# Six places instead of two for the first pass's weights

### What is the reference?

```python
z = _rmsnorm(x) @ w_in                       # 1024 x 3336 for the branches, 3 x 1024 for the gates
merged = sigmoid(ga) * (ya @ w_br_a) + sigmoid(gb) * (yb @ w_br_b) + sigmoid(gc) * (yc @ w_br_c)
x = x + merged @ w_out
x = x + _peer(_rmsnorm(x), peer_wq, k1, k2, u, v)   # gates * gelu(x . u[experts]), times v[experts]
```

### What does the change do?

In the first pass the 60 loads up to the output projection (16 of the input projection, 12 gate parts, 24 merge units, 8 of the output projection) go round six places: the two of `wbuf` and four in memory of the ring, behind the early gate products. A load waits for the unit six before it. The tables are still loaded behind unit 1, the bias now behind load 11, and the reload of x behind the second merge unit. The loads of the queries and of the later passes use two places as before. Some rare transfers share semaphores, which makes room for four new ones.

```diff
+DEEP = 6
+FIRST = NZ + EARLY + 3 * KC + NO
...
-        w_in = [s["w_in0"], s["w_in1"]]
+        w_in = [s[f"w_in{k}"] for k in range(DEEP)]
...
+        deep = arena[:, NT * ZW + 2048 + EARLY * TOK:NT * ZW + 2048 + EARLY * TOK + (DEEP - 2) * KC * ZC].rearrange("p (k n) -> p k n", k=DEEP - 2)
...
+        def place(k):
+
+            return wbuf[:, k, :] if k < 2 else deep[:, k - 2, :]
+
+        def arrived(n):
+
+            return w_in[n % DEEP], 16 * (n // DEEP + 1)
+
         def unit(p, i):
 
-            return p * UNITS + i + (EARLY if p or i >= NZ else 0)
+            if p == 0 and i < FIRST - EARLY:
+                n = i + (EARLY if i >= NZ else 0)
+                return (*arrived(n), place(n % DEEP))
+            n = p * UNITS + i - (FIRST - EARLY)
+            return w_in[n % 2], 16 * (FIRST // DEEP + n // 2 + 1), place(n % 2)
...
+            used = [(s["o_mm"], NT * (NO - DEEP + 1), NT * (NO - DEEP + 2))]
...
+            def used_up(n):
+
+                if n < NZ:
+                    return s["z_mm"], NT * (n + 1)
+                if n < NZ + EARLY:
+                    return s["gate_mm"], n - NZ + 1
+                if n < FIRST - NO:
+                    return s["br_mm"], n - NZ - EARLY + 1
+                return s["o_mm"], NT * (n - FIRST + NO + 1)
+
+            def first_weights(steps):
+
+                for n in range(FIRST):
+                    if n in steps:
+                        steps[n]()
+                    if n >= DEEP:
+                        sp.wait_ge(*used_up(n - DEEP))
+                    lo = 0
+                    if n < NZ:
+                        src, hi = w_z[n], HALF * ZP
+                    elif n < NZ + EARLY:
+                        src, hi = w_merge[n - NZ], KC * P
+                    elif n < FIRST - NO:
+                        src, hi = w_merge[n - NZ - EARLY], 12 * P
+                        lo = KC * P if n < NZ + 2 * EARLY else 0
+                    else:
+                        src, hi = w_o[n - FIRST + NO], HALF * OC
+                    sp.dma_start(place(n % DEEP)[:, lo:hi], src[:, lo:hi]).then_inc(w_in[n % DEEP], 16)
...
-                weights(w_z, (HALF, ZP), NZ, s["z_mm"], NZ * tiles_before(p), tiles, [lambda: load_bias(p)] if p else [load_tables], None if p else lambda: load_bias(p))
                 if p == 0:
-                    weights(w_merge, (12, P), EARLY, s["gate_mm"], 0, 1, part=lambda i: (0, 2 / 3))
...
+                    first_weights({2: load_tables, 12: lambda: load_bias(0), NZ + EARLY + 2: lambda: reload_x(0)})
+                else:
+                    weights(w_z, (HALF, ZP), NZ, s["z_mm"], NZ * tiles_before(p), tiles, [lambda: load_bias(p)])
...
-                    pe.wait_ge(w_in[u % 2], 16 * ((NZ + u) // 2 + 1))
+                    pe.wait_ge(*arrived(NZ + u))
```

More of the change, by code:

```diff
@@ L62 @@
 EARLY_AT = ({3: 1, 5: 2, 6: 1, 8: 1, 9: 0}, {3: 1, 5: 2, 6: 1, 8: 1, 9: 2})
+DEEP = 6
+FIRST = NZ + EARLY + 3 * KC + NO
+assert FIRST % DEEP == 0
 RING = 8
@@ L148 @@
 state_out_tr state_out_sb consts_in early_out
-outs w_in0 w_in1 kept zs_out zs_in xs_in sample_y state_stored state_c_stored b_n c_load sel_in bsel_in smp_out c_round0 c_round1 c_round2 c_round3 k_load caches_in kscr smp_a smp_p smp_v
+outs w_in0 w_in1 w_in2 w_in3 w_in4 w_in5 kept zs_out zs_in xs_in sample_y state_c_stored c_load sel_in smp_out c_round0 c_round1 c_round2 c_round3 k_load caches_in smp_a smp_p smp_v
 stats_v topk_v""".split()
@@ L391, in sample_early @@
                 sp.dma_start(row_[W - 1:W, :, :], zs_scr[:, c:c + P].unsqueeze(0)).then_inc(s["k_load"], 16)
-                sp.dma_start(out[:, W - 1, :], zs_scr[:, c:c + P]).then_inc(s["kscr"], 16)
+                sp.dma_start(out[:, W - 1, :], zs_scr[:, c:c + P]).then_inc(s["outs"], 16)
             sp.dma_start(pool_s[:, HIST - 1, :], zs_scr[:, PIN0:PIN0 + 512]).then_inc(s["outs"], 16)
@@ L407, in sample_loads @@
             sp.dma_start(zs, zs_scr).then_inc(s["zs_in"], 16)
-            sp.dma_start(spool[0:NS * HIST, :], state_pool.rearrange("n r c -> (n r) c")).then_inc(s["b_n"], 16)
-            sp.dma_start(bsel.rearrange("p n m -> p (n m)"), selmat[0:NS, NS + P:NS + P + D]).then_inc(s["bsel_in"], 16)
+            sp.dma_start(spool[0:NS * HIST, :], state_pool.rearrange("n r c -> (n r) c")).then_inc(s["zs_in"], 16)
+            sp.dma_start(bsel.rearrange("p n m -> p (n m)"), selmat[0:NS, NS + P:NS + P + D]).then_inc(s["zs_in"], 16)
             sp.wait_ge(s["kept"], 16 * 3)
@@ L439, in sample_tensor @@
             last.then_inc(s["smp_p"], SMP["p"].step("a_ktr"))
-            pe.wait_ge(s["zs_in"], 16)
+            pe.wait_ge(s["zs_in"], 16 * 3)
             for h in range(CH):
@@ L448, in sample_tensor @@
             last.then_inc(s["smp_p"], SMP["p"].step("b_xtr"))
-            pe.wait_ge(s["b_n"], 16)
             for c in range(4):
@@ L475, in sample_tensor @@
             tr(ps[0:64, 6, P:2 * P], Sn, ident).then_inc(s["smp_p"], SMP["p"].step("a_str"))
-            pe.wait_ge(s["bsel_in"], 16)
             pe.wait_ge(s["smp_v"], SMP["v"].at("b_y"))
@@ L764, in gain, with weights @@
                 sp.dma_start(grow[:, :], at(gains, which * D, [[0, P], [1, D]])).then_inc(s["g_in"], 16)
-            used = [None]
-            def weights(src, shape, count, sem, base, per, between=(), later=None, part=lambda i: (0, 1)):
+            used = [(s["o_mm"], NT * (NO - DEEP + 1), NT * (NO - DEEP + 2))]
+            def weights(src, shape, count, sem, base, per, between=()):
                 width = int(np.prod(shape))
-                def load(i, k):
-                    lo, hi = (int(width * x) for x in part(i))
-                    sp.dma_start(wbuf[:, k, lo:hi], src[i][:, lo:hi]).then_inc(w_in[k], 16)
                 for k in range(2):
-                    if used[0]:
-                        sp.wait_ge(used[0][0], used[0][1 + k])
-                    load(k, k)
+                    sp.wait_ge(used[0][0], used[0][1 + k])
+                    sp.dma_start(wbuf[:, k, 0:width], src[k]).then_inc(w_in[k], 16)
                 for step in between:
@@ L782, in weights @@
                 for i in range(2, count):
-                    if i == 8 and later:
-                        later()
                     sp.wait_ge(sem, base + per * (i - 1))
-                    load(i, i % 2)
+                    sp.dma_start(wbuf[:, i % 2, 0:width], src[i]).then_inc(w_in[i % 2], 16)
                 used[0] = (sem, base + per * (count - 1), base + per * count)
+            def used_up(n):
[23 more added lines that the diff above has]
+                    sp.dma_start(place(n % DEEP)[:, lo:hi], src[:, lo:hi]).then_inc(w_in[n % DEEP], 16)
             def tiles_from(a, p):
@@ L834, in store_last_state @@
                 sp.wait_ge(s["state_out_sb"], 1)
-                sp.dma_start(c_p.rearrange("h e d -> e h d"), state_out.rearrange("p (h d) -> p h d", h=CH)).then_inc(s["state_stored"], 16)
+                sp.dma_start(c_p.rearrange("h e d -> e h d"), state_out.rearrange("p (h d) -> p h d", h=CH)).then_inc(s["outs"], 16)
                 sp.dma_start(n_p.rearrange("h d -> d h"), CT[:, :, CD], allow_slow_non_contiguous=True).then_inc(s["outs"], 16)
@@ L841, in _ @@
                 tiles = len(tiles_of(p))
-                weights(w_z, (HALF, ZP), NZ, s["z_mm"], NZ * tiles_before(p), tiles, [lambda: load_bias(p)] if p else [load_tables], None if p else lambda: load_bias(p))
                 if p == 0:
-                    weights(w_merge, (12, P), EARLY, s["gate_mm"], 0, 1, part=lambda i: (0, 2 / 3))
[L845 to L850, removed]
+                    first_weights({2: load_tables, 12: lambda: load_bias(0), NZ + EARLY + 2: lambda: reload_x(0)})
+                else:
+                    weights(w_z, (HALF, ZP), NZ, s["z_mm"], NZ * tiles_before(p), tiles, [lambda: load_bias(p)])
+                    if p == LAST:
+                        store_z()
+                    weights(w_merge, (12, P), 3 * KC, s["br_mm"], 3 * KC * p, 1,
+                            ([store_states, lambda: sample_loads(sp)] if p == LAST else []) + [lambda: reload_x(p)])
+                    weights(w_o, (HALF, OC), NO, s["o_mm"], NO * tiles_before(p), tiles)
                 gain(1, 2 * p + 1)
@@ L858, in _ @@
             sp.dma_start(y_s, xin_s).then_inc(s["y_out"], 16)
-            sp.wait_ge(s["outs"], 16 * 3)
+            sp.wait_ge(s["outs"], 16 * 6)
             sp.wait_ge(s["caches_in"], 16 * 5)
-            sp.wait_ge(s["state_stored"], 16)
             sp.wait_ge(s["state_c_stored"], 16 * 4)
-            sp.wait_ge(s["kscr"], 16 * 2)
             sp.wait_ge(s["y_out"], 16 * (TILES + 1))
@@ L930, in project @@
                 for c in range(NZ):
-                    k, pair, half = c % 2, c // 2, c % 2
-                    pe.wait_ge(w_in[k], 16 * (unit(p, c) // 2 + 1))
-                    wv = wbuf[:, k, :].rearrange("p (c n) -> p c n", c=HALF)
+                    pair, half = c // 2, c % 2
```

(23 more changed lines are left out.)

### Where does the old version spend its time?

The page is one execution under the profiler, slowest core; times in us unless marked ns, Lnnn a source line. Parts: engine busy times, 40 slices in busy tenths (PEclk is TensorE's granted clock), DMA queues, the critical chain, the costliest instruction groups (busy, mean ns, idle before and its releaser), DMA issues.

```text
span 3540.2 us, 31315 instructions
## 1 busy us (share of the span) xinstructions
PE 3065.8 (87%) x9822; PEld 1768.0 (50%) x9822; DVE 2327.9 (66%) x5259; ACT 1082.6 (31%) x3269; POOL 1227.7 (35%) x1043
## 2 busy tenths in 40 slices
PE   7979799989987899989997999988998798777777
PEld 4667554545655544445665644443566453232222
DVE  1331578785566778795566888887667678864444
ACT  1220243342212343442222333343221233332222
POOL 0100244342433334343333433343344335444432
PEclk9999899999998999999998999998999899999999
DMA  5333899999999899999999999998999999999998
GB/s 168 103 119 134 311 416 415 377 399 361 420 419 381 360 383 421 398 394 373 417 420 400 410 421 392 395 387 332 396 420 419 396 376 402 421 416 421 421 421 353
DMA packets 205477, 1309.14 MB, mean 370 GB/s; under 512 B 27106, under 2 KB 29226, under 8 KB 72663
## 3 DMA queue, kind: packets, MB, share of 16 engines
q0 software_dynamic: 152800, 1084.63, 75.2%
q1 hardware_dynamic: 48599, 210.97, 15.4%
q10 hardware_dynamic: 3912, 11.54, 1.0%
HBM read 1292.71 MB, written 15.51 MB: 370 GB/s over the span
## 4 chain that ended last, share of the span: by engine, by line
PE 56%; DMA 27%; DVE 10%; ACT 4%; issue 3%; POOL 1%; ACTq 0%; DVEq 0%; POOLq 0%
PE ps L898 24%; DMA arena<-uv,eidx 20%; PE ps L940 10%; PE ps L1115 6%; PE ps L1153 6%; DVE arena L1561 4%; DMA wbuf<-w_merge 3%; PE ps L1119 3%; PE ps L1136 2%; DMA wbuf<-w_o 2%; DVE xx L1516 1%; PE ps L958 1%; ACT wgt L1240 1%; POOL arena L2049 1%; ACT dgs L1247 1%
## 5 line engine op out<-in xcount | busy, mean ns | idle before, releaser
L2049 POOL DMA_INDIRECT arena<-uv,eidx x1032 | 1212.0, 1174 | 2129.9 <-PE ps L898 1579.8
L898 PE MATMUL ps<-arena,dgs 128*128 128x512 f32 x3196 | 1544.3, 626 | 288.5 <-ACT dgs L1247 268.9
L1561 DVE CUSTOM_DVE_ANT_0 arena<-arena,xx 128x1024 f32<-128x1024 f32 x1024 | 1239.1, 1221 | 625.1 <-DMA arena<-uv,eidx 607.7
L898 PEld LDWEIGHTS ps<-arena,dgs 128*128 128x128 f32 x3196 | 613.9, 199 | 1039.8 <-issue 625.3
L1228 ACT ACTIVATE gel<-dots 128x2 f32<-128x2 f32 x516 | 104.2, 202 | 1417.1 <-DVE dots L1561 1416.5
L940 PE MATMUL ps<-wbuf,xT 128*128 128x420 f32 (+1 forms) x1152 | 426.6, 520 | 12.7 <-DMA wbuf<-w_z 11.9
L1115 PE MATMUL ps<-xT,wbuf 128*128 128x256 f32 (+1 forms) x1344 | 313.9, 387 | 11.0 <-DMA wbuf<-w_merge 9.3
L940 PEld LDWEIGHTS ps<-wbuf,xT 128*128 128x128 f32 (+1 forms) x1152 | 204.6, 180 | 235.6 <-issue 221.5
L1516 DVE SCALAR_TENSOR_TENSOR xx<-arena,wgt,xx 128x1024 f32<-128x1024 f32 x225 | 288.3, 1281 | 46.8 <-ACT wgt L1240 44.2
L1115 PEld LDWEIGHTS ps<-xT,wbuf 128*128 128x128 f32 x1344 | 257.3, 193 | 77.9 <-DMA wbuf<-w_merge 25.3
L1247 ACT ACTIVATE dgs<-cst,wgt 128x128 f32<-128x128 f32 x799 | 286.7, 395 | 16.3
(11 more groups left out here) (367 smaller groups left out, 1976.4 us busy)
## 6 DMA issues: line engine op xcount, KB each, us to landing
wbuf<-w_merge SPq DMA_DIRECT2D x84, 768.0 KB
wbuf<-w_z SPq DMA_DIRECT2D x64, 840.0 KB
wbuf<-w_q SPq DMA_DIRECT2D x64, 512.0 KB
arena<-uv,eidx POOLq DMA_INDIRECT x1032
wbuf<-w_o SPq DMA_DIRECT2D x32, 512.0 KB
xin<-x_prompt SPq DMA_DIRECT2D x8, 1024.0 KB, 9.4
wbuf<-w_merge SPq DMA_DIRECT2D x12, 512.0 KB
grow<-gains SPq DMA_DIRECT2D x8, 512.0 KB
```

The costliest lines, as they stand in the source:

```text
L898: done = mm(ps[:, half, :], dgs[:, j, :], ring[:, j, row_], start=(q == 0), stop=(q == P - 1), skip_group_check=True)
L1561: v.tensor_tensor_reduce(ring[:, j, 0:D], ring[:, j, 0:D], x, 1.0, 0.0, ALU.mult, ALU.add, dots[:, j:j + 1]).then_inc(s["dotted"], 1)
L2049: g.indirect_dma_start(ring[:, j, :], None, uv, bass.IndirectOffsetOnAxis(ap=experts, axis=0)).then_inc(got[j], 16)
```

### How long did it take before?

| what | before |
|---|---|
| time, median of three (lowest, highest) | 3546.41 us (3535.94, 3547.11) |
| span of the profiled execution (its own time) | 3540.2 us |
| TensorE busy | 3065.8 us, 87% |
| VectorE busy | 2327.9 us, 66% |
| GpSimd busy | 1227.7 us, 35% |
| DMA over the span | 370 GB/s |
| 30 to 60 us: TensorE busy, granted clock, DMA share, GB/s | 18.11 us, 0.77, 0.45, 112 |
| 60 to 90 us, the same | 30.00 us, 1.00, 0.54, 193 |
| 210 to 240 us, the same | 21.59 us, 0.89, 0.35, 108 |
| 270 to 300 us, the same | 30.00 us, 1.00, 0.46, 158 |
| 420 to 450 us, the same | 28.45 us, 1.00, 0.99, 386 |

### What did the forecast say?

TensorE was taken to bound the first pass, standing still mostly for weight units asked for two units ahead. Gains of 13 + 9 + 11 + 1, about 34 us, less a little, led to 3514 us, range 3500 to 3532 us.

### Did it help?

Run time went down by 1.2%.

| | before | after |
|---|---|---|
| median (lowest to highest) | 3541.18 us (3532.66 to 3547.11, 4 runs) | 3500.78 us (3483.17 to 3501.94, 4 runs) |
| ratio, 95% interval | | 0.9876 [0.9858, 0.9893] |
| span of the profiled execution | 3540.2 us | 3498.5 us |

The account below looks back on a forecast made before the run.

Parts of the forecast that it names:

- The projection: Input projection, first pass: its one wait of 11.9 us and matmuls running about 1.5 us long would go, 13 us.
- The early gates: Early gates, first pass: 11.4 us of waits and two slow groups, partly covered by VectorE and ScalarE waits; 9 of some 16 us.
- The merge: Merge, first pass: six pairs of branch parts give 7 us, the gap and slow group behind them nearly 5; counted 11 together.
- The output projection: Output projection, first pass: it would give 1 or 2 us; 1 was counted in the sum.
- The stop before the queries' first unit: Queries' first load, before the first gather: it stands behind two stores in the queue as before, so that wait stays.
- The carry to the end: From first gather to end: the shift of about 34 us arrives nearly whole, less a little for new waits and changed meetings.
- The opposite case: Start and later passes: four more loads in flight delay first units and attention; time ends near 3560 us; slower given 0.02.

### Why was the prediction right in its direction and too small in its size?

**The cause.** The first pass had been standing still for weight loads, and with six units asked for ahead it does not. With all six places kept but each load held back until the unit two before it was done, the kernel took 0.9989 [0.9972, 1.0006] of the time before, against 0.9876 [0.9858, 0.9893] with six ahead. All of the gain is in that distance. The first gather came at 348.14 us instead of 390.87, and the end moved by 41.7 us in the profiled executions.

**The projection: foreseen 13 us, measured 13.55.** One stop of 11.89 us and the slow matmuls behind it went. With two units ahead in the projection alone the first gather came 14.1 us later again. The load that had been late went out at 7.49 us instead of 33.43, 26 us earlier where some 23 had been foreseen. What made it late was not its distance alone: asked for at 33.43 us it took 17.45 us, where a load of its size takes 4.4 us after 110 us. With three ahead in the whole pass (a single run) the stop moved one unit on and fell to 6.46 us; that unit's load, asked for at 33.49 us, took 17.67 us, and the stop ended at the same moment, 51.20 us. The 1 MB write of the bias table, issued at 27.8 us, is the traffic that fits; no run took it away.

**The early gates: foreseen 9 us, measured 16.26. This is the step that failed.** The prediction took part of these gaps for waits that the branches have anyway on VectorE and ScalarE, and discounted some 16 us to 9. With two ahead for the twelve gate loads alone the branch stage took 101.10 us, with six 83.84: all of it hung on the loads. What VectorE and ScalarE owed the branches had been ready early. The branch matmuls that stood behind a late gate group until 148.45 us, 14.4 us after the start of the branch matmuls two gate groups earlier (134.09), now come 9.3 us after those (120.55 and 129.87), without a wait of their own; the largest new wait of TensorE in this stage is 0.15 us. Two gate groups behind long stops also ran 5.41 and 6.31 us for 3.62. The trace of before could have shown that nothing was covered (timeline, start us, us, what, idle before):

```profile
141.45 0.68 DVE L1742 COPY grow<-ps 128x512 f32<-128x512 f32 x1
...
143.21 5.41 PE L958 MATMUL ps<-xT,wbuf 128*128 128x256 f32 x16 [3.08 <-DMA wbuf<-w_merge]
...
145.01 0.36 ACT L1337 ACTIVATE arena<-ps 128x256 f32<-128x256 f32 x1
...
148.45 1.05 PE L1048 MATMUL ps<-arena,grow 128*128 128x129 f32 x8
```

VectorE's copy, which the branch matmuls at 148.45 us read, ended at 142.13 us, before the late gate group ahead of them had started. ScalarE had emptied the place in PSUM for the next gate group at 145.37 us. Without its stop of 3.08 us and at full speed the late group would have ended at 143.75 us and the branch matmuls behind it by 145.7 us (an estimate from these rows), so the late load covered neither, as the 0.15 us of the kernel after bears out. That the matmuls at 148.45 us follow without a gap does not show this by itself, as a wait can end unseen while another lasts.

Why those loads were late is shown as well. With two places as before and only GpSimd's copies of the caches moved behind the gates (a single run), the branch stage took 83.84 us, just as with six. The twelve 512 KB loads then landed in 3.4 us (median), under the 3.45 us that one unit's matmuls take. In the kernel before four of them took 8.64 to 10.97 us. The prediction had named only the distance as the reason; in this stage it was the distance together with 2.2 MB of slow copies.

The Trainium skill, page "DMA: Bandwidth & Descriptors", section "Why a DMA increments its semaphore by 16 and not by 1", says that a transfer is spread over up to 16 engines, that some shapes use only a few of them, and that it is complete only when each engine's share is. By that rule a weight load on all 16 would wait for one engine if that one held most of a copy; the trace gives only the mean over the engines, so no run here shows it.

**The merge: foreseen 11 us, measured 10.88.** Here the old distance alone was too short: in the kernel before the chain of waits shows 2.55 to 3.15 us between the release of a place and the start on the 256 KB branch part loaded into it, against the 2.0 us for which its predecessor's matmuls ran. With two ahead in merge and output only, the merge took 94.02 us instead of 84.78 and the kernel 3512.92 us.

**The output projection: foreseen 1 us, measured 2.32.** Its weights now all come ahead; the sum was 1 us short. The stop before the queries' first unit stayed, as foreseen (5.02 before, 5.39 after), since that load stands behind two stores.

**The carry to the end: foreseen nearly whole, and so it was** within what executions differ: 42.73 us at the first gather, 41.7 at the end. It is not so in every profiled execution: with two ahead in the projection alone, 14.1 us at the first gather had become 3.2 us at the end, as the later passes ran 11 us shorter, and nothing in that edit touches them. Why is open. The opposite case, that more loads in flight would delay the first units, did not come: the first two units take 14.30 to 28.70 us against 14.29 to 27.6, about 1 us of slower matmuls at the very start. A variant with two ahead has them as well (6.73 us for the first group, 6.01 in the kernel before), and one with six ahead in the projection does not (5.81), so they are not from the loads.

In sum 34 us were foreseen at the first gather and 42.73 came. Seven of the nine missing are the gates. The predicted 3514 us stands against a median of 3500.78, at the lowest edge of the range of 3500 to 3532; against the median of 3546.41 on which it was built, the ratio of 0.9876 means 44 us where 32 had been forecast, and against that of 3541.18 us over four runs it gives 3497 us, below the range.

### What carries over to other kernels?

Where a double-buffered load is late, look first at what else moves at that moment, not only at the load's size: here copies of 2.2 MB cost 16 us beside the gates, and moved into the merge they cost 41. Buy distance where memory lies idle; three units were enough for the gates, but the projection and the merge needed more: by their times, a 1 MB reload and the end of the copies stood in the way of the merge, and a 1 MB write in that of the projection. Before discounting a wait as "covered anyway", look when the operands of the instructions behind it were ready; if that was before the moment at which they could have started without the wait, the wait is worth its full length.

### What did the runs show of the hardware?

Copies can slow other loads far beyond their bytes. A 512 KB gate load takes 3.4 us with no copy under way and 8.64 to 10.97 us beside them. From 174 to 204 us the kernel before moves little and yet its gate loads are late (windows of the kernel before: length, busy of PE, PEld, DVE, ACT, POOL, granted clock, DMA share, GB/s):

```profile
174.00:184.00 10.00, 10.00 (x52) 8.25 (x50) 6.47 (x10) 0.60 (x2) 1.24 (x3) 1.00 0.28 69
184.00:194.00 10.00, 6.79 (x38) 5.87 (x38) 5.93 (x17) 4.79 (x19) 0.00 (x0) 1.00 0.58 166
194.00:204.00 10.00, 8.88 (x49) 7.06 (x49) 6.00 (x10) 1.79 (x3) 0.00 (x0) 1.00 0.28 92
```

Only 28 to 58% of the engines' time is taken, the gate loads included; the mean share does not tell whether one engine is full.

A stop costs more than its length. Around the stop of the projection TensorE is granted half its clock (windows of the kernel before, the same columns):

```profile
44.00:48.00 4.00, 0.00 (x0) 0.00 (x0) 0.00 (x0) 0.00 (x0) 0.00 (x0) 0.50 0.43 63
48.00:52.00 4.00, 1.07 (x2) 0.71 (x3) 0.00 (x0) 0.00 (x0) 0.00 (x0) 0.50 0.53 213
52.00:56.00 4.00, 4.00 (x7) 1.98 (x7) 0.00 (x0) 0.00 (x0) 0.00 (x0) 0.54 0.11 37
56.00:60.00 4.00, 4.00 (x12) 2.11 (x12) 0.00 (x0) 0.00 (x0) 0.00 (x0) 1.00 0.00 0
```

That is the lower of its two levels, 1.2 GHz: 7 matmuls in 4 us against 12. The engine had stood still since 39.04 us. The Trainium skill, page "TensorE: Matmul & The Clock Gate", section "What's actually happening", says that the throttled clock is the default and that activity releases it; the trace agrees here, with 0.50 in the stop and 1.00 from 56 us on. At the start of the execution it does not: TensorE is idle until 10.85 us, and the rows show 1.00 from the first matmul on. The clock can also fall after a stop has ended: TensorE stood still from 140.13 to 143.21 us ahead of a gate group, and the granted clock is 1.00 from 142 to 144 us and 0.60 from 144 to 146, and that is the group of 5.41 us. With six ahead the clock is 1.00 in every window of 30 us up to 300 us.

And the passes behind the first gather, with the same instructions, took 3139.5 to 3156.2 us in eight profiled executions, a spread of 16.7 us, as large as one stage's gain. What sets it was not found.
